# Encoder kernel on eight cores: last quarter of the second MLP product by column parts, last weight block in four pieces, final root on ScalarE, output stored from two queues

## The chip, the cores and the metric

The kernel runs on the 8 cores of one Trainium2 chip. Each core owns 64 of the 512 token rows and streams all the weights for itself; the cores do not talk to each other. The time is that of the slowest core, in device microseconds (us). The profile is one execution, shown on the slowest core, core 3. PE is TensorE, DVE is VectorE, ACT is ScalarE, POOL is GpSimd, SP is SyncE; a q behind an engine's name means its instruction queue (semaphore waits, DMA issues).

## What is computed

One layer of a hybrid encoder with model width 1024 and MLP width 4096, and a final norm. Cut to what the change touches:

```python
merged = gate_r * o_ret + gate_p * o_pool + gate_m * o_mem      # o_mem = (attention into memory) @ w_mem_o
x = x + merged @ w_out[l]
h = rms_norm(x, norm2_g[l])
x = x + jnp.square(jax.nn.relu(h @ w_ff1[l])) @ w_ff2[l]
return rms_norm(x, final_norm_g)
# rms_norm: x * rsqrt(mean(x*x) + EPS) * g, all in float32
```

## The kernel before, in words

All weights lie in DRAM as one array `stream` of 76 blocks, [128 partitions x 2048 columns] of float32, 1 MB each, in the order in which they are used. SP loads them into a ring of 10 buffers (`ring`); block n may start to load when PE has used block n - 10 (`load_blocks`, semaphore `block_used`). The last block is loaded in two halves: the second half has a semaphore of its own, `tail_in`. The order of the work on each engine is the order in which the code is written; semaphores join the engines.

Products (`project`, line 351) keep 64 columns of activations as the stationary operand and move the weights through PE, 512 columns at a time. A result is 64 tokens x 1024 columns and lies in one PSUM bank as 128 partitions x 512: the upper 64 partitions hold the left half of the columns. One block is 4 matmuls in the code, and 8 PE records in the trace, since a float32 matmul shows two. `project_part` (line 367) does the same for half the columns, 256 at a time, and reads the same blocks twice; it is used for the memory branch's product (`o_mem`) and for the output projection (`out`), so that the work behind the first part starts while the second is computed.

The MLP: `ff1_0` to `ff1_3` make the hidden activations in four groups, `ff2` (16 blocks) multiplies them into one bank. The norm's factor in front of the MLP is applied at its end, as the scalar `inv_ms2`. The tail, once the 16 blocks are used:

- DVE, line 1115: x2 = ff2 * inv_ms2 + x1, in two column parts of 256.
- ACT, line 790: sum of squares of each part (ACTIVATE, then a read of the accumulator).
- DVE, line 1118: x2 * gain for the right part.
- PE, line 638: a product with the constant `pair`, two columns wide, that adds the two partition halves' sums.
- DVE, line 1120: mean square plus EPS. POOL, line 1146: power -0.5.
- ACT, line 796, scales the right part; DVE, line 1123, the left part.
- SP, line 314: two stores of 128 KB, one behind the other; line 315 waits for both.

PSUM banks are handed out by the list `BANK_USES` in turn, eight banks.

Of the kernel before, what the change touches and what calls it, by code (L numbers as in the profile page):

```python
# [58 lines left out]
for _name, _count in (("k", 2), ("qm", 4), ("gate_r", 4), ("gate_p", 4), ("mk", 2), ("pool", 2), ("gate_m", 4),  # L59
                      ("g", 4), ("v", 4), ("o_pool", 2), ("mv", 2), ("o_ret", 4), ("o_mem", 2), ("out", 4),  # L60
                      ("ff1_0", 4), ("ff1_1", 4), ("ff1_2", 4), ("ff1_3", 4), ("ff2", 16)):
# [16 lines left out]
BY_BLOCKS = {"vx": "v", "vy": "v", "ax": "mv", "ay": "mv", "o_mem1": "o_mem", "out1": "out"}  # L78
# [8 lines left out]
def encoder_kernel(nc, x_rot, mem, stream, params, cos_d, sin_d, band_d,  # L87
                   grp_d, gain_rows_d, sel_d, out):
    ctx = ExitStack()
    with ctx:  # L90
# [117 lines left out]
        ssq_f, ms_f, rms_f = tiny("ssq_f", 4), tiny("ms_f", 2), tiny("rms_f", 2)  # L208

# [7 lines left out]
        late_in, stored = sem("late_in"), sem("stored")  # L217
        tail_in, final_in = sem("tail_in"), sem("final_in")
# [25 lines left out]
        x2_ready, x2_squared, ms_f_set, rms_f_set = (sem(n) for n in ("x2_ready", "x2_squared", "ms_f_set", "rms_f_set"))  # L244
# [81 lines left out]
        def _(pe):  # L326
# [10 lines left out]
            def project(stage, lhs, blocks=None):  # L337
# [3 lines left out]
                for b in range(count) if blocks is None else blocks:  # L341
# [12 lines left out]

            def project_part(stage, lhs, part, blocks=None):

                first, count = STAGES[stage]
                name, width = f"{stage}{part}", HALF // 2
                for b in range(count) if blocks is None else blocks:
                    if b == 0:  # L360
                        open_bank(name)
                    w = block_in(first + b)
                    for kk in range(2):
# [5 lines left out]
                    if part:  # L369
                        last.then_inc(block_used, 1)  # L370
                    elif b == count - 1:
                        last.then_inc(full(name)[0], 1)
# [897 lines left out]
```

## Time and profile before

| | |
|---|---|
| median of the 2 runs shown | 266.72 us (263.86 and 269.57) |
| the profiled execution, time | 264.49 us |
| its span on the slowest core (first to last instruction) | 262.8 us |
| spans of the eight cores | 259.9 to 262.8 us |
| busy on core 3 | PE 210.7 us (80%), DVE 73.0, ACT 57.0, POOL 13.1 |
| moved by DMA on core 3 | 83.95 MB, 319 GB/s over the span |

The profiled execution's time is 1.7 us longer than its longest span; that is start and end of the launch, outside what the trace shows.

### The profile page before, as it was taken

What the parts mean: (1) busy time and instruction counts of PE and PEld (TensorE: products, weight loads), DVE (VectorE), ACT (ScalarE), POOL (GpSimd) and SP (SyncE); (2) the same over time, 40 slices, a digit from 0 to 9 for tenths busy, and PEclk for the clock granted to TensorE, in tenths of its full rate; (3) what the DMA queues carried; (4) which work ended last, traced back from release to release, by engine and by line L of the source; (5) the groups of instructions that cost most, each with busy time, mean ns of one, the idle gap of its engine ahead of it and who ended that gap; (6) DMA issues with size and microseconds to landing.
All of it is one profiled execution on the core that took longest, in us unless ns stands there. A gap on an engine that the chain in (4) does not pass through costs nothing.

```text
span 262.8 us, 3421 instructions; the slowest of 8 cores (259.9 to 262.8 us)
## 1 busy us (share of the span) xinstructions
PE 210.7 (80%) x1190; PEld 118.3 (45%) x1190; DVE 73.0 (28%) x146; ACT 57.0 (22%) x96; POOL 13.1 (5%) x23
## 2 busy tenths in 40 slices
PE   0759989999899999999999879767666767655581
PEld 0748865352896334997863444222212222111120
DVE  0386778854537100231710401101010100000002
ACT  2374626744645241010000001000100000000002
POOL 2102005301000000000100000000000000000001
PEclk9988999999999999999999999999999999999997
DMA  5999999999999999999999999999999999999921
GB/s 142 314 292 382 323 339 339 342 349 333 357 324 319 354 330 350 334 334 340 348 334 355 335 347 343 325 335 319 362 337 342 335 348 338 354 342 344 299 98 40
DMA packets 12808, 83.95 MB, mean 319 GB/s; under 512 B 1572, under 2 KB 1910, under 8 KB 3192
## 3 DMA queue, kind: packets, MB, share of 16 engines
q1 hardware_dynamic: 12648, 83.72, 93.8%
q8 instruction: 10, 0.16, 0.4%
q10 hardware_dynamic: 144, 0.02, 0.1%
q14 instruction: 6, 0.05, 0.1%
HBM read 83.47 MB, written 0.26 MB: 319 GB/s over the span
## 4 chain that ended last, share of the span: by engine, by line
DMA 50%; PE 41%; DVE 3%; issue 2%; ACT 1%; SPq 1%; POOLq 0%; DVEq 0%; ACTq 0%
DMA ring<-in_stream 50%; PE bank L351 12%; PE bank L391 6%; PE bank L393 6%; PE bank L392 6%; PE bank L424 4%; PE bank L480 3%; PE bank L367 2%; PE bank L469 1%; DVE wk_lo L840 1%; ACT wk_hi L673 1%; SPq L295 1%; DVE decay L901 1%; DVE far L899 0%; DVE near L900 0%
## 5 line engine op out<-in xcount | busy, mean ns | idle before, releaser
L351 PE MATMUL bank<-ring,hidT 128*64 128x512 f32 x128 | 30.8, 601 | 16.8 <-DMA ring<-in_stream 16.8
L351 PE MATMUL bank<-ring,h2T 128*64 128x512 f32 x128 | 30.6, 600 | 13.2 <-DMA ring<-in_stream 13.1
L351 PE MATMUL bank<-ring,h_near 128*64 128x512 f32 x160 | 34.9, 593 | 0.0
L351 PEld LDWEIGHTS bank<-ring,hidT 128*64 128x64 f32 x128 | 9.2, 136 | 37.7 <-issue 37.7
L351 PEld LDWEIGHTS bank<-ring,h2T 128*64 128x64 f32 x128 | 9.3, 136 | 30.9 <-issue 30.9
L351 PEld LDWEIGHTS bank<-ring,h_near 128*64 128x64 f32 x160 | 11.3, 137 | 21.8 <-issue 21.6
L391 PE MATMUL bank<-hr_hi,wk_hi 128*128 128x512 f32 x32 | 13.3, 416 | 3.9 <-DVE wk_lo L840 3.9
L1094 DVE TENSOR_SCALAR relu<-bank 128x512 f32<-128x512 f32 x4 | 2.8, 691 | 43.6 <-PE bank L351 43.6
L1115 DVE SCALAR_TENSOR_TENSOR x<-bank,inv_ms,x 128x256 f32<-128x256 f32 x2 | 0.9, 480 | 47.5 <-PE bank L351 47.5
L840 DVE SCALAR_TENSOR_TENSOR wk_lo<-ring,params,wk_hi 128x512 fp32r<-128x512 f32 x16 | 11.5, 750 | 8.3 <-ACT wk_hi L673 7.9
L673 ACT ACTIVATE wk_hi<-ring,params 128x512 fp32r<-128x512 f32 x16 | 11.1, 720 | 12.1 <-PE bank L393 7.9
L436 PE MATMUL bank<-ident,x_nat 128*128 128x128 f32 x32 | 6.5, 399 | 8.4 <-DMA x_nat<-in_x_rot 8.4
L393 PE MATMUL bank<-hr_hi,wk_lo 128*128 128x512 f32 x32 | 12.9, 404 | 0.0
L392 PE MATMUL bank<-hr_lo,wk_hi 128*128 128x512 f32 x32 | 12.9, 404 | 0.0
L779 ACT ACTIVATE hidT<-bank 128x512 f32<-128x512 f32 x4 | 2.4, 597 | 45.2 <-PE bank L379 45.2
L436 PEld LDWEIGHTS bank<-ident,x_nat 128*128 128x128 f32 x32 | 6.3, 218 | 8.3 <-issue 8.3
L391 PE MATMUL bank<-mr_hi,wk_hi 128*128 128x256 f32 x32 | 9.1, 285 | 1.1 <-DVE wk_lo L840 1.1
L790 ACT ACTIVATE y<-x 128x256 f32<-128x256 f32 x2 | 0.8, 408 | 41.1 <-DVE x L1115 41.1
L367 PE MATMUL bank<-ring,mrgT 128*64 128x256 f32 x64 | 7.6, 383 | 2.5 <-DMA ring<-in_stream 1.6
L391 PE MATMUL bank<-wk_hi,hr_hi 128*128 128x256 f32 x32 | 9.2, 286 | 0.0
L392 PE MATMUL bank<-mr_lo,wk_hi 128*128 128x256 f32 x32 | 9.1, 283 | 0.0
L393 PE MATMUL bank<-mr_hi,wk_lo 128*128 128x256 f32 x32 | 9.1, 283 | 0.0
(175 smaller groups left out, 299.1 us busy)
## 6 DMA issues: line engine op xcount, KB each, us to landing
ring<-in_stream SPq DMA_DIRECT2D x75, 1024.0 KB, 24.2
x_nat<-in_x_rot SPq DMA_DIRECT2D x4, 512.0 KB, 8.7
mem_nat<-in_mem SPq DMA_DIRECT2D x2, 512.0 KB, 26.1
ring<-in_stream SPq DMA_DIRECT2D x2, 512.0 KB, 27.2
grp<-in_grp SPq DMA_DIRECT2D x1, 256.0 KB, 24.3
out<-y SPq DMA_DIRECT2D x2, 128.0 KB, 1.8
cos<-in_cos_table SPq DMA_DIRECT2D x1, 128.0 KB, 14.0
sin<-in_sin_table SPq DMA_DIRECT2D x1, 128.0 KB, 15.9
```

Of the source, the lines that this page charges most:

```text
L295: sp.dma_start(x_nat[:, t, :], x_rot[t * P:(t + 1) * P, :]).then_inc(rows_in[t], 16)
L351: last = pe.matmul(dst[half * TOK:(half + 1) * TOK, :], lhs(k), w[:, c:c + HALF], start=k == 0, stop=k == 2 * count - 1)
L367: last = pe.matmul(psum(name)[half * TOK:(half + 1) * TOK, 0:width], lhs(k), w[:, c:c + width], start=k == 0, stop=k == 2 * count - 1)
L391: pe.matmul(dst, wh, xh, start=first, stop=False)
L392: pe.matmul(dst, wh, xl, start=False, stop=False)
L393: return pe.matmul(dst, wl, xh, start=False, stop=last)
L424: last = pe.matmul(psum(uses[i])[half * TOK:(half + 1) * TOK, 0:width], lhs(k, head), w[:, c:c + width], start=k == 0, stop=k == KD - 1)
L436: last = pe.transpose(psum(name)[:, j * P:(j + 1) * P], rows[:, t, f:f + P], ident[:, :])
L480: last = pe.matmul(psum("pool")[0:NEAR, :], hN[:, k, :], w[:, kk * S:(kk + 1) * S], start=k == 0, stop=k == KD - 1)
L673: act.activation(wk_hi[:, (q % CHUNKS) * S:(q % CHUNKS + 1) * S], ring[n % RING][:, (q % 4) * S:(q % 4 + 1) * S], ACT.Copy, scale=gain[:, ...
L840: dve.scalar_tensor_tensor(out=wk_lo[:, c], in0=ring[n % RING][:, (q % 4) * S:(q % 4 + 1) * S], scalar=gain[:, k:k + 1], in1=r32(wk_hi[:, ...
L1094: dve.tensor_scalar(relu[g % 2][:, :], psum(name)[:, :], 0.0, None, ALU.max).then_inc(relu_set, 1)
```

## The change

- `ff2` keeps the first 12 blocks. The last quarter of w_ff2's rows is laid out anew in `stream`: two blocks with the left 256 columns of each half (`ff2_0`), then two with the right ones (`ff2_1`), each with a bank of its own. PE does them 256 columns at a time. DVE adds the first three quarters to x1 before (`x1 = ff2 * inv_ms2 + x1`, in place), then each part as it comes.
- The last block is loaded in four pieces of 256 KB instead of two of 512 KB, with a semaphore for each.
- `o_mem` and `out` go whole, 512 columns at a time, by `project`; `project_part` is gone. Both transposes of the merged rows stand ahead of `out`.
- The left part's squares stay on ACT, the right part's move to DVE. Mean and root become one ACTIVATE Sqrt (scale 1/D, bias EPS from `eps_f`, reading PSUM), and DVE takes the reciprocal; POOL does nothing at the end. A Sqrt on two columns (`warm_root`) runs on ACT behind the last hidden group.
- ACT scales the left part and stores it from its own queue; DVE scales the right part and SP stores it.

```diff
@@ sync: load_blocks @@
-                    whole = D if n == BLOCKS - 1 else BLOCK
+                    whole = HALF if n == BLOCKS - 1 else BLOCK
                     sp.dma_start(ring[n % RING][:, 0:whole], stream[n][:, 0:whole]).then_inc(raw_in[n % RING], 16)
-                    if whole < BLOCK:
-                        sp.dma_start(ring[n % RING][:, whole:], stream[n][:, whole:]).then_inc(tail_in, 16)
+                    for kk in range(1, BLOCK // whole):
+                        c = slice(kk * whole, (kk + 1) * whole)
+                        sp.dma_start(ring[n % RING][:, c], stream[n][:, c]).then_inc(tail_in[kk], 16)
...
-            for c in range(2):
-                cols = slice(c * HALF // 2, (c + 1) * HALF // 2)
-                sp.wait_ge(y_ready[c], 1)
-                sp.dma_start(out[:, cols], y[:, cols]).then_inc(stored, 16)
-            sp.wait_ge(stored, 32)
+            sp.wait_ge(y_ready[1], 1)
+            sp.dma_start(out[:, HALF // 2:], y[:, HALF // 2:]).then_inc(stored[1], 16)
+            sp.wait_ge(stored[1], 16)
+            sp.wait_ge(stored[0], 16)
@@ tensor @@
-            for part in range(2):
-                project_part("o_mem", att_head, part)
+            project("o_mem", att_head)
...
             turn_merged(0)
-            pe.wait_ge(mrgT_ready, 1)
-            project_part("out", halves_of(mrgT), 0, (0,))
             turn_merged(1)
-            project_part("out", halves_of(mrgT), 0, (1,))
-            pe.wait_ge(mrgT_ready, 2)
-            project_part("out", halves_of(mrgT), 0, (2, 3))
-            project_part("out", halves_of(mrgT), 1)
+            for part in range(2):
+                pe.wait_ge(mrgT_ready, part + 1)
+                project("out", halves_of(mrgT), (2 * part, 2 * part + 1))
...
-            for g in range(FF_GROUPS):
+            for g in range(FF_GROUPS - 1):
...
+            pe.wait_ge(hidT_ready, FF_GROUPS)
+            for part in range(2):
+                first, count = STAGES[f"ff2_{part}"]
+                name, width = f"ff2_{part}", HALF // 2
+                open_bank(name)
+                for b in range(count):
+                    w = block_in(first + b)
+                    for kk in range(4):
+                        j = 4 * b + kk
+                        if first + b == BLOCKS - 1 and kk:
+                            pe.wait_ge(tail_in[kk], 16)
+                        for half in range(2):
+                            c = kk * HALF + half * width
+                            last = pe.matmul(psum(name)[half * TOK:(half + 1) * TOK, 0:width],
+                                             hidden((FF_GROUPS - 1) * KD + j), w[:, c:c + width],
+                                             start=j == 0, stop=j == KD - 1)
+                    last.then_inc(block_used, 1)
+                if part == 0:
+                    open_bank("norm_f")
+            for part in range(2):
+                pe.wait_ge(x2_squared[part], 1)
+                last = pe.matmul(psum("norm_f")[:, 0:2], pair[:, :], ssq_f[:, 2 * part:2 * part + 2],
+                                 start=part == 0, stop=part == 1)
             last.then_inc(full("norm_f")[0], 1)
@@ scalar @@
+            act.wait_ge(eps_set, 1)
+            act.activation(warm_root[:, :], eps_f[:, :], ACT.Sqrt)
             act.wait_ge(x1_squared, 1)
-            for c in range(2):
...
+            act.wait_ge(x2_ready, 1)
+            act.activation(y[:, 0:HALF // 2], x2[:, 0:HALF // 2], ACT.Square, accum_out=ssq_f[:, 0:1])\
+                .then_inc(x2_squared[0], 1)
+
+            act.wait_ge(*full("norm_f"))
+            act.activation(ms_f[:, :], psum("norm_f")[:, 0:2], ACT.Sqrt, bias=eps_f[:, 0:1], scale=1.0 / D)\
+                .then_inc(ms_f_set, 1)
             act.wait_ge(x2g_set, 1)
+            act.wait_ge(x2_squared[0], 1)
             act.wait_ge(rms_f_set, 1)
-            act.wait_ge(x2_squared, 2)
-            act.activation(y[:, HALF // 2:], x2g[:, HALF // 2:], ACT.Copy, scale=rms_f[:, 0:1]).then_inc(y_ready[1], 1)
+            act.activation(y[:, 0:HALF // 2], x2g[:, 0:HALF // 2], ACT.Copy, scale=rms_f[:, 0:1]).then_inc(y_ready[0], 1)
+            act.wait_ge(y_ready[0], 1)
+            act.dma_start(out[:, 0:HALF // 2], y[:, 0:HALF // 2]).then_inc(stored[0], 16)
@@ vector @@
-            for c in parts:
-                dve.scalar_tensor_tensor(out=x2[:, c], in0=psum("ff2")[:, c], scalar=inv_ms2[:, 0:1], in1=x1[:, c],
-                                         op0=ALU.mult, op1=ALU.add).then_inc(x2_ready, 1)
...
+            link(dve.scalar_tensor_tensor(out=x1[:, :], in0=psum("ff2")[:, :], scalar=inv_ms2[:, 0:1], in1=x1[:, :],
+                                          op0=ALU.mult, op1=ALU.add))
+            for n, c in enumerate(parts):
+                dve.wait_ge(*full(f"ff2_{n}"))
+                dve.scalar_tensor_tensor(out=x2[:, c], in0=psum(f"ff2_{n}")[:, 0:HALF // 2], scalar=inv_ms2[:, 0:1],
+                                         in1=x1[:, c], op0=ALU.mult, op1=ALU.add).then_inc(x2_ready, 1)
+                dve.wait_ge(x2_ready, n + 1)
+                if n == 1:
+                    dve.scalar_tensor_tensor(out=y[:, c], in0=x2[:, c], scalar=1.0, in1=x2[:, c], op0=ALU.mult,
+                                             op1=ALU.mult, accum_out=ssq_f[:, 2:3]).then_inc(x2_squared[1], 1)
+                dve.tensor_tensor(x2g[:, c], x2[:, c], gain_f[:, c], ALU.mult).then_inc(x2g_set, 1)
+            dve.wait_ge(x2g_set, 2)
+            dve.wait_ge(x2_squared[1], 1)
+            dve.wait_ge(ms_f_set, 1)
+            dve.reciprocal(rms_f[:, :], ms_f[:, :]).then_inc(rms_f_set, 1)
             dve.wait_ge(rms_f_set, 1)
...
+            dve.tensor_scalar(y[:, parts[1]], x2g[:, parts[1]], rms_f[:, 0:1], None, ALU.mult).then_inc(y_ready[1], 1)
```

On PE, at the end of the program, this stands before (x4 is one block; `hidT_61` is the last hidden group, `ring_45` to `ring_48` hold the last four blocks):

```order
L351 MATMUL bank<-ring_51,hidT_60 64x512 x4
L351 MATMUL bank<-ring_52,hidT_60 64x512 x4
L351 MATMUL bank<-ring_43,hidT_60 64x512 x4
L351 MATMUL bank<-ring_44,hidT_60 64x512 x4
L351 MATMUL bank<-ring_45,hidT_61 64x512 x4
L351 MATMUL bank<-ring_46,hidT_61 64x512 x4
L351 MATMUL bank<-ring_47,hidT_61 64x512 x4
L351 MATMUL bank<-ring_48,hidT_61 64x512 x4
L638 MATMUL bank<-ssq_f,pair 128x2 x2
```

and this now:

```order
L351 MATMUL bank<-ring_43,hidT_60 64x512 x4
L351 MATMUL bank<-ring_44,hidT_60 64x512 x4
L625 MATMUL bank<-ring_45,hidT_61 64x256 x8
L625 MATMUL bank<-ring_46,hidT_61 64x256 x8
L625 MATMUL bank<-ring_47,hidT_61 64x256 x8
L625 MATMUL bank<-ring_48,hidT_61 64x256 x8
L633 MATMUL bank<-ssq_f,pair 128x2 x2
```

The last four blocks are done in twice as many matmuls of half the width; the order of blocks stays.

On DVE, at the end, with the semaphores that each instruction waits for, before:

```order
L1115 SCALAR_TENSOR_TENSOR x_67<-bank,inv_ms_140,x_66 128x256 [waits relu_set,hidT_ready,block_used,x1_squared,gain_set]
L1115 SCALAR_TENSOR_TENSOR x_67<-bank,inv_ms_140,x_66 128x256
L1118 TENSOR_TENSOR x2g<-x_67,gain_f 128x256 [waits x2_ready]
L1120 TENSOR_SCALAR ms_f<-bank 128x2 [waits bank_full4]
L1123 SCALAR_TENSOR_TENSOR y<-x_67,rms_f,gain_f 128x256 [waits rms_f_set,x2_squared]
```

and now:

```order
L1114 SCALAR_TENSOR_TENSOR x_66<-bank,inv_ms_140,x_66 128x512 [waits relu_set,hidT_ready,block_used,x1_squared,gain_set]
L1118 SCALAR_TENSOR_TENSOR x_67<-bank,inv_ms_140,x_66 128x256 [waits vec_step,block_used]
L1124 TENSOR_TENSOR x2g<-x_67,gain_f 128x256 [waits x2_ready]
L1118 SCALAR_TENSOR_TENSOR x_67<-bank,inv_ms_140,x_66 128x256 [waits block_used]
L1122 SCALAR_TENSOR_TENSOR y,ssq_f<-x_67 128x256 [waits x2_ready]
L1124 TENSOR_TENSOR x2g<-x_67,gain_f 128x256
L1128 RECIPROCAL rms_f<-ms_f 128x2 [waits x2g_set,x2_squared1,ms_f_set]
L1130 TENSOR_SCALAR y<-x2g,rms_f 128x256 [waits rms_f_set]
```

Behind the last matmul DVE now has five instructions for the right part, of which L1122 is new there, and the four ahead of the last `block_used` belong to earlier data. L1118 waits for one semaphore where L1115 waited for several.

## Rows read from the trace of the kernel before

**Rows 1.** The page: span, and the shares of the chain that ended last.

```profile
span 262.8 us, 3421 instructions; the slowest of 8 cores (259.9 to 262.8 us)
...
DMA 50%; PE 41%; DVE 3%; issue 2%; ACT 1%; SPq 1%; POOLq 0%; DVEq 0%; ACTq 0%
```

**Rows 2.** Stretches of core 3: engines' busy us (instructions), granted clock, DMA share, GB/s.

```profile
145.00:161.00 16.00, 13.00 (x107) 8.01 (x104) 4.29 (x9) 1.04 (x3) 0.00 (x0) 1.00 1.00 345
...
222.00:248.00 26.00, 16.34 (x70) 4.90 (x71) 0.00 (x0) 0.00 (x0) 0.00 (x0) 1.00 0.99 340
...
252.00:256.00 4.00, 3.42 (x17) 1.20 (x16) 0.00 (x0) 0.00 (x0) 0.00 (x0) 1.00 0.10 39
```

**Rows 3.** The 11 blocks issued at 140 to 165 us: issue to landing.

```profile
DMA to landing us min/median/max: 18.5/22.3/26.7
```

**Rows 4.** Second half of the last block: issue and landing, core 3, then core 5.

```profile
L292 SPq DMA_DIRECT2D ring<-in_stream x1: 1351/1351/1351, 227.4 to 227.4; - x1
DMA to landing us min/median/max: 27.6/27.6/27.6
...
L292 SPq DMA_DIRECT2D ring<-in_stream x1: 807/807/807, 223.8 to 223.8; - x1
DMA to landing us min/median/max: 28.3/28.3/28.3
```

**Rows 5.** The last stretch in order of time, core 3: start us, us, instruction.

```profile
252.59 3.65 PE L351 MATMUL bank<-ring,hidT 128*64 128x512 f32 x16 [0.58 <-DMA ring<-in_stream]
...
256.49 0.88 DVE L1115 SCALAR_TENSOR_TENSOR x<-bank,inv_ms,x 128x256 f32<-128x256 f32 x2 [47.55 <-PE bank L351]
...
257.73 0.75 PE L638 MATMUL bank<-ssq_f,pair 128*128 128x2 f32 x4 [1.48 <-ACT y L790]
257.79 0.19 ACT L790 ACTIVATION_READ_ACCUMULATOR y<-x 128x1 f32 x1
258.59 0.16 DVE L1120 TENSOR_SCALAR ms_f<-bank 128x2 f32<-128x2 f32 x1 [0.69 <-PE bank L638]
258.89 0.69 POOL L1146 TENSOR_TENSOR rms_f<-ms_f,minus_half 128x2 f32<-128x2 f32 x1 [132.81 <-DVE ms_f L1120]
259.74 0.51 ACT L796 ACTIVATE y<-x2g,rms_f 128x256 f32<-128x256 f32 x1 [1.76 <-POOL rms_f L1146]
...
260.32 0.82 SPq L314 DMA_DIRECT2D out<-y  x2
```

**Rows 6.** The two stores (line 314): issue to landing.

```profile
DMA to landing us min/median/max: 1.7/1.8/1.8
```

**Rows 7.** Halves of 256 columns on PE at 155 us (line 367); core 5's end.

```profile
155.56 4.54 PE L367 MATMUL bank<-ring,mrgT 128*64 128x256 f32 x40 [1.63 <-DMA ring<-in_stream]
...
248.93 4.36 PE L351 MATMUL bank<-ring,hidT 128*64 128x512 f32 x16 [0.79 <-DMA ring<-in_stream]
```

**Rows 8.** Groups by line and shape: busy us, mean ns of one, idle before.

```profile
L655 ACT ACT_TABLE_LOAD x2 | 2.6, 1283 | 8.8 <-PE bank L351 8.8
...
L756 ACT ACTIVATE expo<-bank,row_max 128x256 f32<-128x256 f32 x2 | 0.9, 469 | 0.0
...
L645 ACT ACTIVATE warm<-minus_half 128x8 f32<-128x8 f32 x1 | 0.2, 209 | 0.0
...
L913 DVE SCALAR_TENSOR_TENSOR mem_squares<-mem_nat 128x1024 f32<-128x1024 f32 x2 | 2.4, 1218 | 0.0
...
L1123 DVE SCALAR_TENSOR_TENSOR y<-x,rms_f,gain_f 128x256 f32<-128x256 f32 x1 | 0.5, 484 | 1.0 <-POOL rms_f L1146 1.0
...
L1118 DVE TENSOR_TENSOR x2g<-x,gain_f 128x256 f32<-128x256 f32 x1 | 0.4, 425 | 0.1
...
L1102 DVE RECIPROCAL inv_ms<-ms 128x2 f32<-128x2 f32 x1 | 0.2, 166 | 0.2 <-DVE ms L1100 0.2
```

**Rows 9.** ACT's one DMA before, `params` at 1.1 us: issue, and landing.

```profile
L643 ACTq DMA_DIRECT2D params<-in_params x1: 404/404/404, 1.1 to 1.1; - x1
...
DMA to landing us min/median/max: 7.4/7.4/7.4
```

More of the change, by code:

```diff
@@ L60 @@
                       ("g", 4), ("v", 4), ("o_pool", 2), ("mv", 2), ("o_ret", 4), ("o_mem", 2), ("out", 4),
-                      ("ff1_0", 4), ("ff1_1", 4), ("ff1_2", 4), ("ff1_3", 4), ("ff2", 16)):
+                      ("ff1_0", 4), ("ff1_1", 4), ("ff1_2", 4), ("ff1_3", 4), ("ff2", 12), ("ff2_0", 2), ("ff2_1", 2)):
     STAGES[_name] = (BLOCKS, _count)
@@ L208, in encoder_kernel @@
         ssq_f, ms_f, rms_f = tiny("ssq_f", 4), tiny("ms_f", 2), tiny("rms_f", 2)
+        eps_f, warm_root = tiny("eps_f", 2), tiny("warm_root", 2)
         bank = [ctx.enter_context(nc.psum_tensor(f"bank{b}", [P, S], FP32)) for b in range(8)]
@@ L353, in project @@
                     last.then_inc(block_used, 1)
[L355 to L363, printed above, removed]
-                        k = 2 * b + kk
-                        for half in range(2):
-                            c = kk * D + half * HALF + part * width
-                            last = pe.matmul(psum(name)[half * TOK:(half + 1) * TOK, 0:width], lhs(k), w[:, c:c + width],
-                                             start=k == 0, stop=k == 2 * count - 1)
[L369 to L372, printed above, removed]
             def transpose_halves(name, src, first, tiles):
@@ L1064, in _ @@
             parts = [slice(c * HALF // 2, (c + 1) * HALF // 2) for c in range(2)]
-            for n, c in enumerate(parts):
-                name = f"o_mem{n}"
-                dve.wait_ge(*full(name))
-                dve.tensor_tensor(sig["m"][:, c], sig["m"][:, c], psum(name)[:, 0:HALF // 2], ALU.mult)\
-                    .then_inc(free_sem(name), 1)
-                dve.wait_ge(free_sem(name), BANK_OF[name][1] + 1)
+            dve.wait_ge(*full("o_mem"))
+            for c in parts:
+                link(dve.tensor_tensor(sig["m"][:, c], sig["m"][:, c], psum("o_mem")[:, c], ALU.mult))
                 dve.tensor_tensor(sig["r"][:, c], sig["m"][:, c], sig["p"][:, c], ALU.add).then_inc(merged, 1)
+            dve.sem_inc(free_sem("o_mem"), 1)
             dve.wait_ge(xh_set, 2)
-            for n, c in enumerate(parts):
-                dve.wait_ge(*full(f"out{n}"))
-                dve.tensor_tensor(x1[:, c], psum(f"out{n}")[:, 0:HALF // 2], xh[:, c], ALU.add).then_inc(x1_ready, 1)
+            dve.wait_ge(*full("out"))
+            for c in parts:
+                dve.tensor_tensor(x1[:, c], psum("out")[:, c], xh[:, c], ALU.add).then_inc(x1_ready, 1)
             for c in range(2):
@@ L1084, in _ @@
             dve.wait_ge(h2T_ready, 2)
-            for name in ("mrgT0", "mrgT1", "out0", "out1", "x1T0", "x1T1"):
+            for name in ("mrgT0", "mrgT1", "out", "x1T0", "x1T1"):
                 dve.sem_inc(free_sem(name), 1)
@@ L1225, in weight_stream @@
              "g": g, "v": v, "o_pool": w_pool_o[0], "o_mem": w_mem_o[0], "o_ret": by_halves(w_ret_o[0]),
-             "out": by_halves(w_out[0]), "ff2": by_halves(w_ff2[0])}
+             "out": by_halves(w_out[0])}
+    ff2, whole = by_halves(w_ff2[0]), (FF_GROUPS - 1) * D
+    parts["ff2"] = ff2[:whole]
+    for c in range(2):
+        parts[f"ff2_{c}"] = ff2[whole:].reshape(D, 2, 2, HALF // 2)[:, :, c].reshape(D, HALF)
     for j in range(FF_GROUPS):
```

33 lines of the change are left out of this document (8 added, 25 removed).

## The prediction

> **What bounds the kernel now.** I read the page's head and the chain that ended last first [rows 1]: half of the chain is the stream of blocks, 41% PE. Then a table by stretches [rows 2]. In the middle (145 to 161 us, the stretch whose order changes) and from 222 to 248 us the DMA engines are full (shares 1.00 and 0.99, 345 and 340 GB/s), and PE is idle for 3.0 of 16 and 9.7 of 26 us: the stream sets the pace. In 252 to 256 us the DMA share is 0.10 and PE is busy for 3.4 of 4 us. So there are two things to price: what moves the end of the stream, and what stands behind it. The stretch in order of time [rows 5] shows the second: PE starts the last two blocks at 252.59 us and is done at 256.24; then one engine waits for the next until the second store is issued at about 260.73 (260.32 plus half of 0.82), which takes 1.8 us to land [rows 6], at 262.53; 0.27 us later the span ends at 262.8. From PE's end to the span's end are 6.56 us, and nothing lies beside them.
>
> Does PE or the last piece set 256.24? The last half block is issued at 227.4 and lands 27.6 us later [rows 4], at 255.0. The granted clock is 1.00, so 512 columns at 2.4 GHz keep the records 0.213 us apart; 15 x 0.213 = 3.20, and 0.45 is left for the last. The last four records begin at 252.59 + 12 x 0.213 = 255.15, 0.15 us behind the landing: on core 3 PE sets its own end by a hair. On core 5 the piece lands at 223.8 + 28.3 = 252.1, and its last two blocks take 4.36 instead of 3.65 us [rows 4, 7]: there PE waited 0.7 us for the second half.
>
> **The middle (o_mem and out whole).** It does the same columns in half as many instructions (48 PE records fewer, and 48 twice as long), so PE's time is the same. What goes is the overlap: `out` can start only behind both transposes. What covers it: blocks issued in this stretch land 18.5 to 26.7 us later [rows 3], so six to eight blocks of 3 us each are queued, and PE's order here would have to be later by some 15 us before the DMA engines ran dry. The last block of `out` lands near 155.5 us, where PE waits for it [rows 7]; before, PE still had 40 short records (4.54 us) to do then, now it has 8 long ones, so the ring is released sooner and x1 is ready earlier, by 40 x 0.107 - 8 x 0.213 = 2.6 us. The stream is full and takes no notice. I cost the middle at 0, up or down; if the cover were gone, at most the 1 us of waits for two transposes would show.
>
> **The stream's end.** The four last blocks have the same bytes. The last one comes as four pieces of 2 KB rows, not two of 4 KB. Its landing can be later (more packets) or not; no row shows 2 KB rows alone. By bounds: nothing, to 0.5 us (a sixth of a block of 3.0 us). PE reaches the last quarter 28 short records behind 252.59, at 252.59 + 28 x 0.107 = 255.6, 0.6 us after the landing at 255.0, so this is covered on core 3. I take 0. The extra issues on SP stand 25 us ahead of their landing; even 1.35 us for each [rows 4] is nothing.
>
> **PE's last two blocks.** 32 records of 256 columns. 40 of them took 4.54 us [rows 7]: 39 x 0.107 (256 columns at 2.4 GHz) is 4.17, and 0.37 is left for the last. Their weight loads thus hide. Now 31 x 0.107 + 0.37 = 3.69 us instead of 3.65: **+0.04**. The first part (`ff2_0`) ends before 252.6 us, and its addition, squares and gain on DVE and ACT (some 1.5 us) are done before PE is. On a core that waits for the last piece as core 5 does, a quarter is left behind it instead of a half: 4 short records, 0.69 us, instead of 4 long ones, 1.09, a gain of 0.4. Bounds: -0.4 to +0.1.
>
> **The tail, step by step, from PE's end at 256.28** (256.24 + 0.04):
> - To DVE's addition for the right part. Before, 0.25 us (256.24 to 256.49), with three waits in a row; one wait costs 0.11 (PE's end at 258.48 to DVE at 258.59) [rows 5]. **-0.14** (bounds -0.15 to 0).
> - Addition and squares. Before: from 256.49 to the end of the accumulator's read at 257.98, 1.49 us, since ACT takes both parts in turn. Now: 0.48 for the addition, 0.10 to its successor (DVE's idle ahead of L1118) [rows 8], then the square on DVE. For this shape there is no row; 425 ns (a product of 256 columns) and 484 ns (the three-operand form) are the nearest, and 1218 ns for 1024 columns scaled down by 1.04 ns a column gives 420 [rows 8]. I take 0.43: 1.01 in all. **-0.48** (bounds -0.53 to -0.35, with an accumulator read in sight).
> - PE: 0.50 us from the last squares (257.98) to its end (258.48), as before; the left part's product is done ahead. 0.
> - Mean and root. Before: DVE, POOL, and ACT's last step starts at 259.74; from PE's end at 258.48 that is 1.26 us. Now: 0.11, the Sqrt on ACT, 0.10, the reciprocal on DVE 0.17 [rows 8], 0.10 (the gaps between engines are estimates by the 0.10 and 0.11 above). The Sqrt of two columns with a bias from SBUF lies between 0.21 (8 columns) and 0.47 (256 columns with a bias) [rows 8]; the columns are few, so I take 0.26, near the lower. 0.74 in all. **-0.52** (bounds -0.57 to -0.31).
> - Scaling on ACT: 0.51 as before. DVE's right part is shorter and starts at the same moment. 0.
> - Stores. Before, from 260.25 (259.74 + 0.51) to the issue of the second at 260.73, 0.48 us. Now ACT issues its own 0.10 us behind its scaling, and SP's is out by then: **-0.38**. Landing 1.8 us, span's end 0.27 us later, as before.
>
> DVE's second product with the gain (0.43 us) lies beside PE and the Sqrt. `x1 = ff2 * inv_ms2 + x1` over 512 columns stands behind the twelfth `ff2` block, four blocks ahead of the end, inside the 47.55 us in which DVE was idle [rows 5].
>
> Sum: +0.04 - 0.14 - 0.48 - 0.52 - 0.38 = **-1.48 us**, with bounds of -2.0 and -0.9 (with the first and the last of the bounds above). The profiled execution took 264.49 us: 264.5 - 1.5 = **263.0 us**. The median of the runs shown is 266.72, the mean of 263.86 and 269.57; the profiled one stands 0.6 us from the first, and the sum is made against it alone. A measurement of this kernel can tell about 2% (5.3 us) from no change, so this is a change within it.
>
> **Rivals.**
> 1. *The gain is eaten at the stream's end.* The span is the slowest core's, and it depends on when the last piece lands, 252.1 on core 5 and 255.0 on core 3 [rows 4]. If the new pieces or the new order let the slowest core's stream end 1 to 2 us later, the time stays at 264.5. For: half of the chain is this transfer, and the cores' ends differ by 2.9 us [rows 1]. Against: the same bytes, a full stream.
> 2. *Two table loads in the tail: slower.* A table load takes 1.28 us [rows 8]. The Sqrt needs one; `warm_root` puts it behind the last hidden group, in the stretch of some 47 us in which DVE too was idle [rows 5]. If Square and Copy did not stand in the same table, ACT would load for the Square of the left part (hidden), for the Sqrt (on the path) and for the last Copy (on the path): 2 x 1.28 = 2.6 us, and the time would be 263.0 + 2.6 = 265.6. It decides from 1.5 us, so from the second load on. For: each change to Sigmoid had a load [rows 8]. Against: Copy and Square ran behind Sigmoid's load with no load of their own, down to the tail's [rows 5]. The Trainium skill, page "ScalarE: Activation LUTs", says in "What ACT_TABLE_LOAD costs" that a drain of about 1.38 us comes on top, and in "Table sets: the hidden batching unit" that cheap functions are in every set. By the first, the two loads would be 5.3 us and the time 268.3; by the second, none would stand in the tail. The trace's row is 1.28 us for the load alone.
> 3. *ACT's queue is slow for its first store: slower.* Its only DMA before landed in 7.4 us [rows 9], not 1.8. Then the end comes 5.6 us later, 268.6. It decides from a landing of 3.3 us (1.8 + 1.5). Against: that DMA ran while 2 MB of rows were loading; at the end nothing else moves.
> 4. *More.* If the slowest core waits for its last piece as core 5 does, 0.4 us more is won: 262.6.
>
> That the change does not do what it says is possible in one place: if the left part's work isn't done before PE's end, on a core where PE is late, ACT would still be at the first squares. They need 1.5 us, PE's second part takes 3.7, so no.
>
> **Chances.** Forecast (262.4 to 263.7) 0.66; rival 1 (about 264.5) 0.16; rival 2 (265.6) 0.04; rival 3 (268.6) 0.04; rival 4 (about 262.6) 0.10. The profiled execution and the nearer of the two runs differ by 0.6 us. The range goes from the lower bound, 264.5 - 2.0 - 0.6 = 261.9, over the likeliest case and rivals 1, 2 and 4, to 265.6; beyond it is rival 3. Faster by over 2% would need a gain of 5.3 us, of which the tail has 1.5 and PE's last half block 0.4: 0.03. Slower by over 2% needs both slow rivals or one at more than its bound: 0.03. Within 2%: 0.94.
>
> **What would show it.** In the changed kernel's trace: 32 short records in about 3.7 us; DVE's addition 0.10 us behind them; the Sqrt near 1.8 us behind PE's end and no table load after 230 us; no POOL instruction at the end; ACT's scaling done about 2.9 us behind PE's end (4.0 before); two stores within 0.2 us of each other, landed in 1.8 us; from PE's end to the span's end 5.0 us instead of 6.56. In the middle, DMA share 1.0 and the same GB/s. The prediction is wrong if the span's tail is still over 6 us, or if the last piece lands later against the span's start than the spread of the cores explains.

## The result, and the profile after

| | before | changed |
|---|---|---|
| median of all runs (40 and 41) | 265.14 us | 263.9 us |
| lowest to highest | 263.49 to 270.45 | 262.57 to 274.81 |
| ratio, 95% interval | | 0.996, [0.9943, 0.9977] |
| profiled execution, time and longest span | 264.49, 262.8 | 266.09, 264.2 |
| spans of the cores | 259.9 to 262.8 | 259.3 to 264.2 |

The change makes the kernel faster by 0.4%, 0.6 to 1.5 us, about 1.1. In some executions of either kernel the cores of one die or of both show a lower granted clock (0.87 instead of 0.98) and the time is some 4 us or more longer; the ratios leave these out, the medians of all runs do not. Of the two runs shown beforehand one (269.57) is the fourth longest of the forty; that is why their median, 266.72, lies above 265.14.

The profiled execution of the changed kernel happens to be a long one. Its slowest core is core 1. The page's head and the chain that ended last read as in [rows 1]: stream first, PE second.

```profile
span 264.2 us, 3396 instructions; the slowest of 8 cores (259.3 to 264.2 us)
...
DMA 51%; PE 40%; DVE 4%; issue 2%; ACT 1%; SPq 1%; DVEq 0%; ACTq 0%
```

The stretches that answer to [rows 2] (columns as there; core 1, whose stream ended some 2.8 us later than core 3's did):

```profile
145.00:161.00 16.00, 14.06 (x64) 4.64 (x60) 2.98 (x6) 0.77 (x2) 0.00 (x0) 1.00 0.99 340
222.00:248.00 26.00, 15.93 (x66) 4.80 (x68) 0.00 (x0) 0.00 (x0) 0.00 (x0) 1.00 1.00 338
252.00:256.00 4.00, 2.60 (x22) 1.83 (x24) 0.91 (x2) 0.48 (x2) 0.00 (x0) 1.00 0.13 52
```

The middle moved 340 GB/s instead of 345 with a share of 0.99: still full. Its blocks landed, as in [rows 3], at least 18.7 us behind their issue:

```profile
DMA to landing us min/median/max: 18.7/26.0/30.8
```

The last stretch in order of time, which answers to [rows 5]:

```profile
255.35 3.67 PE L625 MATMUL bank<-ring,hidT 128*64 128x256 f32 x32 [0.51 <-DMA ring<-in_stream]
...
258.95 0.38 PE L633 MATMUL bank<-ssq_f,pair 128*128 128x2 f32 x2
259.13 0.48 DVE L1118 SCALAR_TENSOR_TENSOR x<-bank,inv_ms,x 128x256 f32<-128x256 f32 x1 [3.17 <-PE bank L625]
259.72 0.43 DVE L1122 SCALAR_TENSOR_TENSOR y<-x 128x256 f32<-128x256 f32 x1
260.08 0.08 DVE L1122 DVE_READ_ACCUMULATOR y<-x 128x1 f32 x1
...
260.31 0.35 PE L633 MATMUL bank<-ssq_f,pair 128*128 128x2 f32 x2 [0.97 <-DVE y L1122]
260.76 0.26 ACT L790 ACTIVATE ms_f<-bank,eps_f 128x2 f32<-128x2 f32 x1 [4.73 <-PE bank L633]
261.12 0.17 DVE L1128 RECIPROCAL rms_f<-ms_f 128x2 f32<-128x2 f32 x1 [0.62 <-ACT ms_f L790]
261.38 0.51 ACT L795 ACTIVATE y<-x2g,rms_f 128x256 f32<-128x256 f32 x1 [0.36 <-DVE rms_f L1128]
261.39 0.35 DVE L1130 TENSOR_SCALAR y<-x2g,rms_f 128x256 f32<-128x256 f32 x1
261.82 0.34 SPq L315 DMA_DIRECT2D out<-y  x1
261.96 0.36 ACTq L797 DMA_DIRECT2D out<-y  x1
```

PE ends at 259.02 (255.35 + 3.67), the span at 264.2: 5.18 us, where it was 6.56. Every core shows it: from PE's end to the span's end (the tail) are 6.54 to 6.61 us on the eight cores before and 5.17 to 5.30 after. So this one execution is long because core 1's stream ended late, and not because of its tail. The Sqrt's table load stands 35 us ahead of PE's last two blocks (line 783, start 219.8), where ACT idles:

```profile
L783 ACT ACT_TABLE_LOAD  x1: 1283/1283/1283, 219.8 to 219.8; - x1
L783 ACT ACTIVATE warm_root<-eps_f x1: 203/203/203, 221.1 to 221.1; 128x2 f32<-128x2 f32 x1
```

The stores answer to [rows 6]: SP's (line 315) first, then ACT's (line 797), from issue to landing. ACT's took 0.2 us longer, on all eight cores (2.0 against 1.7 or 1.8):

```profile
DMA to landing us min/median/max: 1.8/1.8/1.8
...
DMA to landing us min/median/max: 2.0/2.0/2.0
```

### The profile page after: what moved, and what is told of

The parts are those of the page before. It is cut to its first block, busy times and chain, and to the rows that moved or that the text cites. A ratio compares the mean times of both kernels' runs of the same rounds, so it can differ in the third digit from the quotient of the medians.

```text
span 264.2 us, 3396 instructions; the slowest of 8 cores (259.3 to 264.2 us)
## 1 busy us (share of the span) xinstructions
PE 210.8 (80%) x1174; PEld 116.3 (44%) x1174; DVE 74.1 (28%) x150; ACT 58.1 (22%) x97; POOL 12.5 (5%) x23
## 4 chain that ended last, share of the span: by engine, by line
DMA 51%; PE 40%; DVE 4%; issue 2%; ACT 1%; SPq 1%; DVEq 0%; ACTq 0%
DMA ring<-in_stream 51%; PE bank L351 12%; PE bank L372 6%; PE bank L374 6%; PE bank L373 6%; PE bank L405 4%; PE bank L461 3%; PE bank L625 1%; PE bank L450 1%; DVE wk_lo L841 1%; ACT wk_hi L669 1%; SPq L298 1%; DVE decay L902 1%; DVE far L900 0%; DVE near L901 0%
## 5 line engine op out<-in xcount | busy, mean ns | idle before, releaser
L351 PE MATMUL bank<-ring,hidT 128*64 128x512 f32 x96 | 23.2, 601 | 13.3 <-DMA ring<-in_stream 13.3
L351 PEld LDWEIGHTS bank<-ring,hidT 128*64 128x64 f32 x96 | 6.9, 136 | 29.0 <-issue 29.0
L1093 DVE TENSOR_SCALAR relu<-bank 128x512 f32<-128x512 f32 x4 | 2.8, 692 | 46.6 <-PE bank L351 46.6
L775 ACT ACTIVATE hidT<-bank 128x512 f32<-128x512 f32 x4 | 2.4, 598 | 47.2 <-PE bank L360 47.2
L1114 DVE SCALAR_TENSOR_TENSOR x<-bank,inv_ms,x 128x512 f32<-128x512 f32 x1 | 0.8, 750 | 36.5 <-PE bank L351 36.5
L372 PEld LDWEIGHTS bank<-hr_hi,wk_hi 128*128 128x128 f32 x32 | 6.4, 201 | 6.5 <-issue 5.2
L625 PE MATMUL bank<-ring,hidT 128*64 128x256 f32 x64 | 7.6, 382 | 1.9 <-DMA ring<-in_stream 1.9
L417 PEld LDWEIGHTS bank<-ident,x_nat 128*128 128x128 f32 x32 | 5.1, 190 | 9.1 <-issue 8.9
L373 PE MATMUL bank<-wk_lo,hr_hi 128*128 128x256 f32 x32 | 9.1, 283 | 0.0
L374 PE MATMUL bank<-wk_hi,hr_lo 128*128 128x256 f32 x32 | 9.1, 283 | 0.0
```

What stands on the lines that cost most here:

```text
L351: last = pe.matmul(dst[half * TOK:(half + 1) * TOK, :], lhs(k), w[:, c:c + HALF], start=k == 0, stop=k == 2 * count - 1)
L372: pe.matmul(dst, wh, xh, start=first, stop=False)
L373: pe.matmul(dst, wh, xl, start=False, stop=False)
L374: return pe.matmul(dst, wl, xh, start=False, stop=last)
L417: last = pe.transpose(psum(name)[:, j * P:(j + 1) * P], rows[:, t, f:f + P], ident[:, :])
L625: last = pe.matmul(psum(name)[half * TOK:(half + 1) * TOK, 0:width], hidden((FF_GROUPS - 1) * KD + j), w[:, c:c + width], start=j == 0, st ...
```

## The experiments

Eight of the runs were timed in five rounds, in two groups of four (before_again, mid_back, two_pieces and whole_end; after_again, pool_root, one_queue and eight_pieces), each group on one chip beside the kernel before. Its medians there are 269.5 and 271.9 us. The ratios' intervals are 0.4 to 1.8% to a side, as wide as the whole effect or wider, and for three runs of the second group there is no ratio. What decides is the tail, from PE's end on the last block to the span's end, on all eight cores of each profile; it differs by no more than 0.2 us within a kernel. It says nothing of an edit that moves PE's end itself. The table gives its range over the cores.

| kernel | ratio, interval | tail, us |
|---|---|---|
| before / again | - / 1.000 [0.9962, 1.0037] | 6.54 to 6.61 / 6.52 to 6.60 |
| changed / again | 0.996 [0.9943, 0.9977] / none | 5.17 to 5.30 / 5.17 to 5.25 |
| mid_back | 0.9954 [0.9917, 0.999] | 5.20 to 5.29 |
| two_pieces | 0.9993 [0.9932, 1.0054] | 5.16 to 5.25 |
| whole_end | 0.9971 [0.9884, 1.0057] | 5.70 to 5.87 |
| pool_root | none | 5.63 to 5.72 |
| one_queue | 1.0148 [0.9966, 1.0331] | 5.28 to 5.39 |
| no_warm | one run | 6.45 to 6.64 |
| squares_act | one run | 5.22 to 5.29 |
| one_store | one run | 5.19 to 5.27 |
| eight_pieces / eight_again | none / one run | 5.18 to 5.23 / 5.14 to 5.26 |

**The controls.** Both kernels unchanged, once more.

> The kernel before, unchanged, as a control. Ratio 1.000; it shows how far a ratio of the same kernel lies from 1 (I expect within 0.3%), and gives a second look at when the last two blocks land. If the landing of the second last block, averaged over the eight cores, differs from that of the first profile (about 251 us) by more than 1 us, then a shift of 1.6 us between two single profiles says nothing about the change.

> The changed kernel, unchanged, as a control beside the next three. Theory 1: ratio 0.995 to 0.997; on each core 3.67 us for PE's last two blocks and 5.2 us from PE's end to the span's end, whenever the second last block lands. Rival (the change makes the stream end later): the second last block lands, averaged over the cores, more than 1 us later than in the kernel before on a chip of the same speed.

The control's ratio is 1.000, with 0.4% to each side. The mean of the eight spans in its profile is 265.8 us, against 261.2 in the first profile of the same kernel; the changed kernel has 261.5 in the first profile and 259.7 in the second (means of the spans that the runs list). One kernel's stream thus ends 1.8 us apart in two executions, and 4.6 us apart on two chips. The second last block lands, averaged over the cores, at 250.8 us in the first profile of before and at 252.5 and 250.6 in the two of the change: its late arrival in the changed kernel's first profile says nothing about the change. The tail is the same in each pair of profiles. One expectation missed: PE's last two blocks took 3.67 us on six cores of after_again, but 4.27 and 4.04 on cores 1 and 6, where PE waited for the pieces. Core 1:

```profile
248.64 4.27 PE L625 MATMUL bank<-ring,hidT 128*64 128x256 f32 x32 [1.28 <-DMA ring<-in_stream]
```

**mid_back: the middle as it was.**

```diff
-            project("o_mem", att_head)
+            for part in range(2):
+                project_part("o_mem", att_head, part)
...
             turn_merged(0)
+            pe.wait_ge(mrgT_ready, 1)
+            project_part("out", halves_of(mrgT), 0, (0,))
             turn_merged(1)
-            for part in range(2):
-                pe.wait_ge(mrgT_ready, part + 1)
-                project("out", halves_of(mrgT), (2 * part, 2 * part + 1))
+            project_part("out", halves_of(mrgT), 0, (1,))
+            pe.wait_ge(mrgT_ready, 2)
+            project_part("out", halves_of(mrgT), 0, (2, 3))
+            project_part("out", halves_of(mrgT), 1)
```

> The changed kernel with the middle as it was (memory product and output projection by two column parts, transposes between). Theory 1 (the stream is full there and PE's order has no say): ratio 0.995 to 0.997, the same as the change, DMA rate in 145 to 161 us unchanged at 340 to 350 GB/s. Rival (the new order in the middle makes the stream end later and eats a part of the tail's gain): ratio 0.992 or less.

0.9954: inside what the change itself gives, and the interval just reaches the rival's 0.992. The stretch (its slowest core, 2) has the same rate:

```profile
145.00:161.00 16.00, 12.52 (x104) 7.72 (x100) 3.94 (x9) 0.77 (x2) 0.00 (x0) 1.00 1.00 340
```

104 records instead of 64, and 340 GB/s both times: no sign that PE's order there has a say in the stream. A cost or gain of up to about 0.4% can't be excluded by the ratio; the full queue is the argument against it.

The end of the same core shows something that no step of the prediction holds. PE stood idle for 2.67 us, the last two blocks then took 5.36 us instead of 3.67, and the granted clock stood at its lower level, 0.50, from 256.3 to 259.6 us, which gives means of 0.56 and 0.59 here:

```profile
256.00:258.00 2.00, 2.00 (x14) 1.46 (x12) 0.00 (x0) 0.00 (x0) 0.00 (x0) 0.56 0.06 23
258.00:260.00 2.00, 2.00 (x14) 1.47 (x12) 0.00 (x0) 0.00 (x0) 0.00 (x0) 0.59 0.00 0
```

So 1.7 us of that span, more than the whole gain, is clock. In the two profiles of the change the last two blocks took 3.67 us on 14 of 16 cores, and PE waited for the pieces on the other two.

**two_pieces: the last block in two halves.**

```diff
-                    whole = HALF if n == BLOCKS - 1 else BLOCK
+                    whole = D if n == BLOCKS - 1 else BLOCK
...
-                        if first + b == BLOCKS - 1 and kk:
-                            pe.wait_ge(tail_in[kk], 16)
+                        if first + b == BLOCKS - 1 and kk == 2:
+                            pe.wait_ge(tail_in[1], 16)
```

> The changed kernel with the last block loaded in two halves instead of four pieces. Theory 1: PE ends 3.67 us behind its start on the second last block either way, the last piece lands 2.5 us behind it; ratio 0.995 to 0.997. Rival (2 KB rows and SP's three slow issues delay the landing): the last landing comes 0.3 to 0.5 us earlier and the ratio is 0.994 or less. A third way: on cores where PE waits for the second half, PE's end is up to 0.4 us later.

On seven cores PE's 32 records took 3.67 us without a gap, as in the change. The ratio is inconclusive. The rival is seen, but smaller: on these cores the last landing is 2.48 to 2.50 us behind that of the second last block, in the change 2.53 to 2.59, so the two more pieces delay it by 0.1 us and not by 0.3 to 0.5. PE hides that, and the four pieces bought nothing on these cores, since PE is behind the last piece anyway: in the change the last piece lands on core 1 at 235.6 + 22.2 = 257.8 us, and PE comes to it at 255.35 + 28 x 0.107 = 258.35.

```profile
L295 SPq DMA_DIRECT2D ring<-in_stream x3: 1270/2809/2851, 231.4 to 235.6; - x3
...
DMA to landing us min/median/max: 22.2/24.4/25.1
```

On core 5 the third way came true. PE waited for the second half and had 8 records left behind it:

```profile
260.77 1.08 PE L625 MATMUL bank<-ring,hidT 128*64 128x256 f32 x8 [0.58 <-DMA ring<-in_stream]
```

It ended 1.22 us behind the last landing. On cores 1 and 6 of after_again, which waited with four pieces, PE ended 0.79 us behind it. That is the 0.4 us of my rival 4: the pieces gain it on a core that waits, and such a core is not the slowest one in either profile of the change.

**whole_end: no column parts.** The last quarter of `ff2` is again computed 512 columns wide, both parts wait for its end, and the last block comes in two halves as before; everything else of the tail stays new.

```diff
-                    whole = HALF if n == BLOCKS - 1 else BLOCK
+                    whole = D if n == BLOCKS - 1 else BLOCK
...
-            link(dve.scalar_tensor_tensor(out=x1[:, :], in0=psum("ff2")[:, :], scalar=inv_ms2[:, 0:1], in1=x1[:, :],
-                                          op0=ALU.mult, op1=ALU.add))
             for n, c in enumerate(parts):
-                dve.wait_ge(*full(f"ff2_{n}"))
-                dve.scalar_tensor_tensor(out=x2[:, c], in0=psum(f"ff2_{n}")[:, 0:HALF // 2], scalar=inv_ms2[:, 0:1],
-                                         in1=x1[:, c], op0=ALU.mult, op1=ALU.add).then_inc(x2_ready, 1)
...
+                dve.scalar_tensor_tensor(out=x2[:, c], in0=psum("ff2")[:, c], scalar=inv_ms2[:, 0:1], in1=x1[:, c],
+                                         op0=ALU.mult, op1=ALU.add).then_inc(x2_ready, 1)
+            dve.wait_ge(x2_ready, 2)
```

> The changed kernel without the column parts and with the last block in two halves, as before; the Sqrt, the squares on DVE, the two store queues and the middle stay new. Theory 1: PE's last two blocks take 3.65 us instead of 3.67; behind them DVE has one addition more (0.40 us), two more waits (0.14), the rest as now: 5.7 us from PE's end to the span's end, instead of 5.2 in the change and 6.56 before; ratio about 0.997 to 0.998. Rival (the column parts bring nothing): 5.2 us and 0.996.

5.75 us in the mean of the cores, 0.54 more than the change. Core 7, in order of time:

```profile
253.40 3.65 PE L353 MATMUL bank<-ring,hidT 128*64 128x512 f32 x16 [1.47 <-DMA ring<-in_stream]
257.30 0.88 DVE L1099 SCALAR_TENSOR_TENSOR x<-bank,inv_ms,x 128x256 f32<-128x256 f32 x2 [48.17 <-PE bank L353]
...
258.29 0.43 DVE L1102 SCALAR_TENSOR_TENSOR y<-x 128x256 f32<-128x256 f32 x1
258.53 0.69 PE L617 MATMUL bank<-ssq_f,pair 128*128 128x2 f32 x4 [1.48 <-ACT y L770]
```

Two additions (0.88) stand ahead of the squares instead of one (0.48), and 0.25 us instead of 0.11 behind PE. The column parts are worth 0.5 us.

**pool_root: mean on DVE, power on POOL, as before.** The early Sqrt goes too.

```diff
-            act.activation(ms_f[:, :], psum("norm_f")[:, 0:2], ACT.Sqrt, bias=eps_f[:, 0:1], scale=1.0 / D)\
-                .then_inc(ms_f_set, 1)
...
-            dve.wait_ge(ms_f_set, 1)
-            dve.reciprocal(rms_f[:, :], ms_f[:, :]).then_inc(rms_f_set, 1)
+            dve.wait_ge(*full("norm_f"))
+            dve.tensor_scalar(ms_f[:, :], psum("norm_f")[:, 0:2], 1.0 / D, EPS, ALU.mult, ALU.add).then_inc(ms_f_set, 1)
...
+            pool.wait_ge(ms_f_set, 1)
+            inv_sqrt(rms_f[:, :], ms_f[:, :], 2).then_inc(rms_f_set, 1)
```

> The changed kernel with mean on DVE and power on GpSimd instead of Sqrt on ScalarE and reciprocal on DVE. By my step for mean and root (1.26 before, 0.74 now) the tail from PE's end is 0.5 us longer: 5.7 us instead of 5.2, ratio about 0.998. Rival (the root was worth less, since another path was nearly as long): under 0.3 us.

5.7 us, 0.5 more. Core 7:

```profile
256.47 0.35 PE L633 MATMUL bank<-ssq_f,pair 128*128 128x2 f32 x2 [0.97 <-DVE y L1117]
256.94 0.16 DVE L1123 TENSOR_SCALAR ms_f<-bank 128x2 f32<-128x2 f32 x1 [0.27 <-PE bank L633]
257.24 0.69 POOL L1148 TENSOR_TENSOR rms_f<-ms_f,minus_half 128x2 f32<-128x2 f32 x1 [130.94 <-DVE ms_f L1123]
258.03 0.51 ACT L790 ACTIVATE y<-x2g,rms_f 128x256 f32<-128x256 f32 x1 [5.79 <-POOL rms_f L1148]
```

From the end of PE's product (256.82) to the scaling 1.21 us, in the change 0.72 (260.66 to 261.38): 0.49.

**one_queue: both stores from SP.**

```diff
-            act.wait_ge(y_ready[0], 1)
-            act.dma_start(out[:, 0:HALF // 2], y[:, 0:HALF // 2]).then_inc(stored[0], 16)
...
+            sp.wait_ge(y_ready[0], 1)
+            sp.dma_start(out[:, 0:HALF // 2], y[:, 0:HALF // 2]).then_inc(stored[0], 16)
```

> The changed kernel with both stores from SP, right part first. SP issues the first 0.08 us behind DVE's scaling and the second some 0.4 us later; a store from SP landed in 1.7 to 1.8 us, one from ScalarE in 2.0. My step forecast 0.38 us for the second queue; with the 0.2 us longer landing, theory 1 says the tail grows by 0.1 us only: 5.3 us instead of 5.2. Rival (my step as forecast): 5.6 us.

5.3 us: the second queue is worth 0.1 us, as theory 1 in the expectation has it, not the 0.38 of my prediction's step. Core 3:

```profile
257.06 0.51 ACT L797 ACTIVATE y<-x2g,rms_f 128x256 f32<-128x256 f32 x1 [0.36 <-DVE rms_f L1128]
257.07 0.35 DVE L1130 TENSOR_SCALAR y<-x2g,rms_f 128x256 f32<-128x256 f32 x1
257.50 0.34 SPq L315 DMA_DIRECT2D out<-y  x1
257.94 0.38 SPq L317 DMA_DIRECT2D out<-y  x1
```

SP's second issue stands 0.37 us behind ACT's scaling (257.57), the change's own 0.07 behind; but it lands in 1.8 us and not in 2.0. The Trainium skill, "DMA: Bandwidth & Descriptors", section "Issuing engines are not separate DMA queues", says that issuing on several engines saves only the sequencer's time for the issue; here it saved 0.30 us of the issue (0.37 less 0.07), and the longer landing gave back two thirds of that. Why ACT's store lands later is open: it is also the one that starts 0.15 us behind another.

**squares_act: right part's squares on ACT.**

```diff
-                if n == 1:
-                    dve.scalar_tensor_tensor(out=y[:, c], in0=x2[:, c], scalar=1.0, in1=x2[:, c], op0=ALU.mult,
-                                             op1=ALU.mult, accum_out=ssq_f[:, 2:3]).then_inc(x2_squared[1], 1)
...
+            act.activation(y[:, HALF // 2:], x2[:, HALF // 2:], ACT.Square, accum_out=ssq_f[:, 2:3])\
+                .then_inc(x2_squared[1], 1)
```

> The changed kernel with the squares of the right part on ScalarE instead of DVE. By the rows: gap 0.10, ACTIVATE 0.42, read of the accumulator until 0.10 later, against DVE's 0.12 + 0.43; so 0.05 to 0.1 us longer: 5.25 to 5.3 us from PE's end, since the gain of 0.48 that I forecast for addition and squares comes from the column parts and not from the engine. Rival (DVE's squares are the gain): 5.6 us.

5.26 us in the middle of the cores, 0.05 more than the change. The engine hardly matters; the part does.

**no_warm: the table load left in the tail.** Without the early Sqrt:

```diff
             act.wait_ge(eps_set, 1)
-            act.activation(warm_root[:, :], eps_f[:, :], ACT.Sqrt)
```

> The changed kernel without the Sqrt that runs ahead (warm_root), so the table that holds Sqrt has to be loaded in the tail. By the row of a table load (1.28 us) the load stands between PE's product and the Sqrt: tail from PE's end to the span's end 6.5 us instead of 5.2, and the whole change would bring nothing. The Trainium skill, page ScalarE: Activation LUTs, section What ACT_TABLE_LOAD costs, adds a drain of about 1.38 us: by it 7.9 us. If the load is placed ahead of the left part's Square or hidden otherwise: 5.2 us.

6.5 us: the load adds 1.3, nearly all that the tail's edits win (6.58 to 5.21, means over the cores). Core 7:

```profile
263.75 0.35 PE L633 MATMUL bank<-ssq_f,pair 128*128 128x2 f32 x2 [0.97 <-DVE y L1121]
264.19 1.28 ACT L789 ACT_TABLE_LOAD   x1 [4.71 <-PE bank L633]
265.48 0.26 ACT L789 ACTIVATE ms_f<-bank,eps_f 128x2 f32<-128x2 f32 x1
265.84 0.17 DVE L1127 RECIPROCAL rms_f<-ms_f 128x2 f32<-128x2 f32 x1 [1.90 <-ACT ms_f L789]
```

The load begins behind PE's product, not ahead of the wait, though ACT had been idle for 4.71 us. A drain of 1.38 us on top, as the Trainium skill ("ScalarE: Activation LUTs", "What ACT_TABLE_LOAD costs") has it, does not show here: the tail grew by 1.30 us in all, on an engine that had long been idle. No load stands at the Copy behind it, so Sqrt, Square and Copy share a table, and my second rival was never there.

**one_store: an attempt at a better tail.** ACT scales 160 columns, DVE 352, one DMA stores all.

```diff
-            act.activation(y[:, 0:HALF // 2], x2g[:, 0:HALF // 2], ACT.Copy, scale=rms_f[:, 0:1]).then_inc(y_ready[0], 1)
+            act.activation(y[:, 0:LEFT], x2g[:, 0:LEFT], ACT.Copy, scale=rms_f[:, 0:1]).then_inc(y_ready[0], 1)
...
+            sp.wait_ge(y_ready[0], 1)
+            sp.dma_start(out[:, :], y[:, :]).then_inc(stored[1], 16)
```

> A version meant to be better than the change: ScalarE scales 160 columns instead of 256, DVE 352, and SP stores the whole output by one DMA of 256 KB when both are done. ScalarE's step takes 0.43 instead of 0.51, DVE's about 0.40; the store starts 0.09 us later and lands in 1.8 us as SP's do, not 2.0 as ScalarE's: 5.0 us from PE's end instead of 5.2. Rival (twice the bytes in one store take longer to land, 2.1 us or more): 5.2 or over.

No gain: 5.19 to 5.27 us, as the rival has it, though the landing is 2.0 and not its 2.1. The scaling took 0.43 and 0.40 us as worked out, but the issue comes 0.12 us behind it, and the 256 KB land in 2.0:

```profile
265.55 0.43 ACT L796 ACTIVATE y<-x2g,rms_f 128x160 f32<-128x160 f32 x1 [0.36 <-DVE rms_f L1128]
265.56 0.40 DVE L1130 TENSOR_SCALAR y<-x2g,rms_f 128x352 f32<-128x352 f32 x1
266.10 0.34 SPq L317 DMA_DIRECT2D out<-y  x1
```

**eight_pieces and eight_again: the second last block in four pieces too.**

```diff
-                    whole = HALF if n == BLOCKS - 1 else BLOCK
+                    whole = HALF if n >= BLOCKS - 2 else BLOCK
...
-                        if first + b == BLOCKS - 1 and kk:
-                            pe.wait_ge(tail_in[kk], 16)
+                        if part == 1 and kk:
+                            pe.wait_ge(tail_in[b][kk], 16)
```

> The changed kernel with the second last block also loaded in four pieces, each with a semaphore. In the change PE starts the last two blocks only when the second last has landed whole, and needs 3.67 us from there, while the last piece lands 2.5 us behind it. With pieces PE is limited by the last landing: 2.5 + 0.1 + 0.7 = 3.3 us from the second last block's landing to PE's end, 0.4 us less. Ratio 0.1 to 0.2% under that of the change. Rival (smaller rows slow the last two blocks): the last landing moves out and eats it, no gain.

> The kernel with the second last block in four pieces too, once more, for a profile with more undisturbed cores. If its gain is real: PE ends 0.8 us behind the last landing (1.25 in the change), and the last landing is not more than 0.2 us later against the arrival of block 60 (45.9 us in both profiles of the change). If the landing is later by 0.4 us or more, the gain is gone.

PE now ends 0.79 us behind the last landing instead of 1.2 to 1.3, as expected. But take the four cores of each profile whose mean granted clock was 0.97 or more. The last landing comes 46.2 and 47.2 us behind block 60's, against 45.9 in the change's two; the second was on a slower chip, where no_warm, squares_act and one_store have 46.4 to 46.6. So the landing is later by 0.3 us in the first and by 0.6 to 0.8 in the second, against a gain of 0.45. By the line that the expectation draws, 0.4 us, the second profile says that the gain is gone, and single cores scatter by over 3 us (45.1 to 48.4). That the pieces cause the delay is not shown; no better version comes of it. What the pieces cost is seen on SP's queue (core 2 of eight_again):

```profile
L295 SPq DMA_DIRECT2D ring<-in_stream x6: 2033/2580/2862, 225.6 to 241.9; - x6
...
DMA to landing us min/median/max: 14.6/21.3/27.1
```

Each of the six pieces on this line took 2.0 to 2.9 us to issue, and the last was issued at 241.9, 14.6 us ahead of its landing.

## Why the prediction was right and where it was wrong

**Where it failed: the size, by the base that it was set on.** The sum was -1.48 us, which is 0.56% of the profiled execution's 264.49. I subtracted it from that one execution and put 263.0 down, beside a stated median of 266.72 us. Read against that median the forecast is a gain of 1.4%, more than three times what was measured. The step is the one that says that the sum "is made against it alone". Forty runs have their median at 265.14, so the profiled execution was 0.6 us on the fast side, and the two-run median 1.6 us on the slow side. A forecast of a difference needed to be carried over as a ratio, 0.994, and 263.0 to be given for what it was, one execution's time less a difference. The time itself, 263.9 in the median, lies inside the range, but just outside the 262.4 to 263.7 that had the chance of 0.66; of the 0.9 us between 263.0 and it, 0.65 is the base.

**The sum against its terms.** Before from [rows 5], after from the rows above:

| step | forecast | measured |
|---|---|---|
| PE's last two blocks | +0.04 | +0.02 (3.65 to 3.67) |
| wait ahead of the addition | -0.14 | -0.14 (0.25 to 0.11) |
| addition and squares | -0.48 | -0.46 (1.49 to 1.03) |
| the norm's product on PE | 0 | 0 (0.50 both) |
| mean and root | -0.52 | -0.54 (1.26 to 0.72) |
| end of scaling to last issue | -0.38 | -0.41 (0.48 to 0.07) |
| last issue to the span's end | 0 | +0.17 (2.07 to 2.24; the landing 1.8 to 2.0) |
| sum | -1.48 | -1.36 |

The one mis-sized term is the landing, held at "1.8 us, as before": a store from ACT's queue lands in 2.0. The terms of "Stores" together were to bring 0.38 us and brought 0.24, and one_queue shows that only 0.11 of that is the second queue's. Most of the rest comes from the order. DVE scales the right part in 0.35 us, so that the first issue is out before ACT is done: with both stores from SP the second issue stands 0.37 us behind ACT's scaling, before 0.48. My step had both effects in one term.

**What held.** The middle at 0, by the rate of 340 GB/s, and by mid_back's ratio only within about 0.4%. The extra pieces at 0 on the cores where PE does not wait; the 0.1 us by which they delay the last landing lies beside PE. The column parts and the root each reversed alone: 0.54 and 0.49 us. That the gap between -1.36 in the tail and the measured -1.1 has a cause is not shown: the interval (-0.6 to -1.5) holds -1.36, and the stream's end scatters by more than the difference.

**The rivals.** The first, a stream that ends 1 to 2 us later and leaves the time as it was, looked likely in the first profile. The total speaks against it: a gain of at least 0.6 us out of 1.36 leaves room for 0.8 us of delay at most. A smaller delay is not excluded. The second is excluded by the trace: no load stands behind the one at 219.8. The third (a first store on ACT's queue in 7.4 us) had the right place and the wrong size, 2.0. The fourth's 0.4 us is real on cores that wait, and those were not the slowest.

## What to carry to other kernels

State a small gain as a difference or ratio against many runs, and never as one profile's time less a sum: here the base was off by half the gain to one side and by more than the gain to the other. A tail in which engines wait for each other can be summed from rows to within 0.2 us (here -1.48 against -1.36), and reversals of one edit, read in the trace on all cores, settle terms that total times can't. Here a second DMA queue at the end was worth 0.1 us, and which part was scaled first decided as much.

## What the runs showed of the hardware that I had not expected

- A store of 128 KB from ACT's queue landed in 2.0 us and one from SP's in 1.7 to 1.8, on all eight cores of the change's profile; one of 256 KB from SP landed in 2.0 in one_store.
- In no_warm, where the kernel does not ask for Sqrt ahead, the table load stands behind the wait of the instruction that needs it: ACT idled 4.71 us and then loaded for 1.28.
- Issuing a block took SP 0.33 us in nearly every case. In the change's profile each of the 24 pieces of the last block behind its first (three on each of eight cores) took 0.9 to 4.8 us to issue. Ten transfers were unfinished when such an issue began, and nine when it ended: it lasts until the next transfer lands, and a piece counts as much as a whole block.
- Near the end PE waits for blocks. After such a wait of 2.67 us (mid_back, core 2), of 2.42 (before, core 6) and of 2.03 (whole_end, core 3) its granted clock fell to its lower level, 0.50, soon after it had begun again; after one of 2.09 us (before_again, core 6) it stayed at 1.00. On the first core it cost 1.7 us at the end. On the other two PE still had four blocks to do, caught up with the stream and ended 1.34 and 1.48 us behind the last landing, almost as without it.
- Two chips ran the same kernel, at granted clocks of 0.97 and over on all cores, in 268.5 to 270.1 us on the one and in 264.65 and 265.33 on the other.
